# The first FFN tile's loads placed in the last grid pair, and the w_ada sums four steps later

### Which function is being tuned?

```python
c_act = jax.nn.silu(c)
for l in range(DEPTH):                       # 2 layers
    mod = c_act @ w_ada[l] + b_ada[l]        # 1024 x 6144: six vectors of 1024
    sh1, sc1, g1, sh2, sc2, g2 = jnp.split(mod, 6, axis=-1)
    h = rmsnorm(x, norm_mix[l]) * (1.0 + sc1[:, None]) + sh1[:, None]
    z = h @ w_in[l]
    ...                                      # three token mixers: dilated attention (oa), pooling (ob), grid attention (oc)
    mix = jnp.concatenate([oa, ob, oc], axis=-1) @ w_out[l]
    x = x + g1[:, None] * mix
    h2 = rmsnorm(x, norm_ffn[l]) * (1.0 + sc2[:, None]) + sh2[:, None]
    gate, up = jnp.split(h2 @ w_ffn_in[l], 2, axis=-1)     # D_FF = 2816
    ffn = (jax.nn.silu(gate) * up) @ w_ffn_out[l]
    x = x + g2[:, None] * ffn
return rmsnorm(x, norm_final)
```

### What was edited?

The FFN stage's buffers are put in another order, so that `wout_sb`, the first x buffer, `mxs`, two of the three FFN weight buffers, `A2b` and `sh2b` fill just the 64 KB of `hT`. Their first loads are issued in the mixer loop, from `PAIR_AT[5] + 2` on, once the last Q and K units have read `hT`. The x and FFN weight buffers are counted from each layer's first tile, so that a layer always begins with buffer 0. The pool units go by block of tokens, not by block of channels. In layer 0's FFN stage, `next_ada` moves from the steps j = 1, 3, ..., 15 to j = 5, 7, ..., 19, and `ada_sum` and `mod_piece` from steps 19 and 20 to the end of the steps; the loads of `stgF` stay at j = 0, 2, ..., 14.

```diff
-    pool = [(cb, t2) for cb in range(2) for t2 in range(4)]
+    pool = [(cb, t2) for t2 in range(4) for cb in range(2)]
...
     place[0] = base
+    wout_sb = sb("wout_sb", [128, 8, D_], BF16)
+    xt3s = [sb("xt3_0", [128, 4, D_], F32)]
+    mxs = sb("mxs", [128, 8, 512], BF16)
+    wis = [sb("wis%d" % i, [128, 2, 8, 256], BF16) for i in range(2)]
     A2b = sb("A2b", [128, D_], F32)
     sh2b = sb("sh2b", [128, D_], F32)
+    assert place[0] <= base + 2 * 8 * S_
...
+                if s == PAIR_AT[5] + 2:
+                    e.wait_ge(s_un, UT[(l, "QK", 5, 1, 3)]["n"] + 1)
+                    e.wait_ge(s_wos, 16 * 8 * (l + 1))
+                    e.dma_start(out=wout_sb[:, :, :], in_=wout_scr[l].rearrange("(k p) n -> p k n", p=128)).then_inc(s_wout, 16)
+                    load_x3(0)
+                    e.wait_ge(s_mst, 16 * STORE_NO[(l, 5)])
+                    e.dma_start(out=sh2b[:, :], in_=mods_scr[l, 3].partition_broadcast(128)).then_inc(s_f2b, 16)
+                    e.dma_start(out=A2b[:, :], in_=mods_scr[l, 4].partition_broadcast(128)).then_inc(s_f2b, 16)
+                if s == PAIR_AT[5] + 16:
+
+                    e.wait_ge(s_mo[0], 16 * (12 * l + 11))
+                    e.wait_ge(s_mo[1], 16 * (12 * l + 10))
+                    for i in range(2):
+                        e.wait_ge(s_po[i], 16 * (4 * l + 1))
+                    load_mix(0)
+                if s == NCH - 1:
+                    e.wait_ge(s_wic, 16 * 32 * (l + 1))
+                    load_wi(0)
+                    load_wi(1)
...
-            load_mix(0)
-            load_x3(0)
-            e.wait_ge(s_mst, 16 * STORE_NO[(l, 5)])
-            e.dma_start(out=sh2b[:, :], in_=mods_scr[l, 3].partition_broadcast(128)).then_inc(s_f2b, 16)
-            e.dma_start(out=A2b[:, :], in_=mods_scr[l, 4].partition_broadcast(128)).then_inc(s_f2b, 16)
-            for n in range(3):
-                load_wi(n)
+            load_wi(2)
...
-                    if l == 0 and 1 <= tt <= 6 and j == 19:
-                        ada_sum(tt)
+                if l == 0 and 1 <= tt <= 6:
+                    ada_sum(tt)
...
                     if l == 0 and 1 <= tt <= 6:
-                        if j % 2 == 1 and j < 16:
-                            next_ada(8 * (tt - 1) + j // 2)
-                        if j == 20:
-                            e.wait_ge(s_adp, tt)
-                            mod_piece(1, tt - 1, pb[7])
+                        if j % 2 == 1 and 5 <= j < 21:
+                            next_ada(8 * (tt - 1) + (j - 5) // 2)
...
+                if l == 0 and 1 <= tt <= 6:
+                    e.wait_ge(s_adp, tt)
+                    mod_piece(1, tt - 1, pb[7])
```

More of the change, by code:

```diff
@@ L348, in build_nc @@
     junk3 = sb("junk3", [128, D_], BF16)
-    wout_sb = sb("wout_sb", [128, 8, D_], BF16)
-    xt3s = [sb("xt3_%d" % i, [128, 4, D_], F32) for i in range(3)]
-    mxs = sb("mxs", [128, 8, 512], BF16)
+    xt3s += [sb("xt3_%d" % i, [128, 4, D_], F32) for i in (1, 2)]
     h2f = sb("h2f", [128, D_], F32)
@@ L355, in build_nc @@
     actb = sb("actb", [128, NJ, 512], BF16)
-    wis = [sb("wis%d" % i, [128, 2, 8, 256], BF16) for i in range(3)]
+    wis.append(sb("wis2", [128, 2, 8, 256], BF16))
     wosb = sb("wosb", [128, NJ, D_], BF16)
@@ L452, in build_nc, with slot_uses @@
     SQ_AT = {4 * s + 7: s for s in range(4)}
-    def x3_count(t):
-        return t // 3 + 1
+    def slot_uses(l, n, per_layer):
+        return l * len(range(n % 3, per_layer, 3)) + n // 3 + 1
     def tile_rows(src, tt):
@@ L586, in load_v16, with load_wi, load_mix, load_x3 @@
                             e.dma_start(out=vt[32 * a:32 * a + 32, j], in_=v[a, j]).then_inc(sm, 16)
+            def load_wi(n):
+                if n >= 3:
+                    e.wait_ge(s_fi, l * 176 + 2 * (n - 2))
+                c0 = 256 * (n % 11)
+                for g in range(2):
+                    e.dma_start(out=wis[n % 3][:, g, :, :], in_=wi_scr[l, :, g * DFF + c0:g * DFF + c0 + 256].rearrange("(k p) c -> p k c", p=128)).then_inc(s_wi[n % 3], 16)
+            def load_mix(tt):
+                t = l * 8 + tt
+                if t >= 1:
+                    e.wait_ge(s_op, 8 * t)
+                e.dma_start(out=mxs[:, :, :], in_=mix_scr[:, :, tt * 512:(tt + 1) * 512].rearrange("k p n -> p k n")).then_inc(s_mx, 16)
+            def load_x3(tt):
+                t = l * 8 + tt
+                if tt >= 3:
+                    e.wait_ge(s_x3o[tt % 3], 128 * (slot_uses(l, tt, 8) - 1))
+                if tt == 2:
+                    e.wait_ge(s_wop, 22 * (l + 1))
+                for q in range(2):
+                    e.dma_start(out=xt3s[tt % 3][64 * q:64 * q + 64, :, :], in_=tile_rows(x_src, tt)[q]).then_inc(s_x3[tt % 3], 16)
             for i in range(4):
@@ L609, in sync_engine @@
                         e.wait_ge(s_ua, UT[(l,) + u]["cnt"])
-                        n = cb * 4 + t2
+                        n = 2 * t2 + cb
                         e.dma_start(out=mix_scr[3 + cb, :, t2 * 1024:(t2 + 1) * 1024], in_=po[n % 2][:, :]).then_inc(s_po[n % 2], 16)
@@ L658, in sync_engine @@
             stage_end()
[L661 to L675, removed]
             def load_ada(i):
@@ L682, in load_ada @@
                 e.dma_start(out=stgF[i % 2][:, :], in_=src).then_inc(s_fb[i % 2], 16)
[L684 to L693, removed]
+            xp = xt3s[2]
             def load_wfo(j):
@@ L731, in sync_engine @@
             for i in range(3):
-                e.wait_ge(s_x3o[i], 128 * sum(1 for t in range(8 * (l + 1)) if t % 3 == i))
+                e.wait_ge(s_x3o[i], 128 * (l + 1) * len(range(i, 8, 3)))
             stage_end()
@@ L819, in unit @@
                     for i in range(2):
-                        mm = e.matmul(pb[U["bank"] + i], lhsT=wpb[:, cb, :], rhs=pd[(cb * 4 + t2) % 2][:, i * 512:(i + 1) * 512], start=True, stop=True, skip_group_check=True)
+                        mm = e.matmul(pb[U["bank"] + i], lhsT=wpb[:, cb, :], rhs=pd[cb][:, i * 512:(i + 1) * 512], start=True, stop=True, skip_group_check=True)
                 mm.then_inc(s_un, 1)
@@ L1050, in ffn_in @@
                 n = t * 22 + j
-                N = n // 2
-                e.wait_ge(s_wi[N % 3], 32 * (N // 3 + 1))
+                N = n // 2 - l * 88
+                e.wait_ge(s_wi[N % 3], 32 * slot_uses(l, N, 88))
                 if j == 0:
@@ L1276, in x_squares @@
                     e.wait_ge(s_sq3, 4 * t + s)
-                e.activation(out=junk3[:, :], in_=xt3s[t % 3][:, s, :], func=AF.Square, accum_out=ssq[:, s:s + 1]).then_inc(s_sq3, 1)
+                e.activation(out=junk3[:, :], in_=xt3s[tt % 3][:, s, :], func=AF.Square, accum_out=ssq[:, s:s + 1]).then_inc(s_sq3, 1)
             def x_root(tt):
@@ L1315, in finish_row @@
                         e.wait_ge(s_y, n - 3)
-                    e.activation(out=junk3[:, :], in_=xt3s[t % 3][:, s, :], func=AF.Square, accum_out=ssqf[:, s:s + 1]).then_inc(s_sqf, 1)
+                    e.activation(out=junk3[:, :], in_=xt3s[tt % 3][:, s, :], func=AF.Square, accum_out=ssqf[:, s:s + 1]).then_inc(s_sqf, 1)
                     e.wait_ge(s_sqf, n + 1)
@@ L1326, in finish_row @@
                 for q in range(2):
-                    e.dma_start(out=tile_rows(x_dst, tt)[q][:, s, :], in_=xt3s[t % 3][64 * q:64 * q + 64, s, :]).then_inc(s_x3o[t % 3], 16)
+                    e.dma_start(out=tile_rows(x_dst, tt)[q][:, s, :], in_=xt3s[tt % 3][64 * q:64 * q + 64, s, :]).then_inc(s_x3o[tt % 3], 16)
             mix_squares(0, 0)
@@ L1478, in take @@
                     if n >= 2:
-                        e.wait_ge(s_un, UT[(l, "PW", (n - 2) // 4, (n - 2) % 4)]["n"] + 1)
+                        e.wait_ge(s_un, UT[(l, "PW", cb, t2 - 1)]["n"] + 1)
                     o = pd[n % 2]
@@ L1584, in wfo_row @@
                 J = l * 22 + j
-                xp = xt3s[(8 * l + 2) % 3]
+                xp = xt3s[2]
                 if j == 0:
@@ L1592, in proj @@
                 t = l * 8 + tt
-                xt = xt3s[t % 3]
+                xt = xt3s[tt % 3]
                 if q == 0:
                     e.wait_ge(s_rm, t + 1)
-                    e.wait_ge(s_x3[t % 3], 32 * x3_count(t))
+                    e.wait_ge(s_x3[tt % 3], 32 * slot_uses(l, tt, 8))
                 s, nh = divmod(q, 2)
@@ L1614, in h2_row @@
                     e.wait_ge(s_h2, n)
-                e.scalar_tensor_tensor(out=h2f[:, :], in0=xt3s[t % 3][:, s, :], scalar=rs[:, s:s + 1], in1=A2b[:, :], op0=ALU.mult, op1=ALU.mult).then_inc(s_h2f, 1)
+                e.scalar_tensor_tensor(out=h2f[:, :], in0=xt3s[tt % 3][:, s, :], scalar=rs[:, s:s + 1], in1=A2b[:, :], op0=ALU.mult, op1=ALU.mult).then_inc(s_h2f, 1)
                 e.wait_ge(s_h2f, n + 1)
@@ L1630, in ffn_add @@
                 s, nh = divmod(g, 2)
-                xs = xt3s[t % 3][:, s, nh * 512:(nh + 1) * 512]
+                xs = xt3s[tt % 3][:, s, nh * 512:(nh + 1) * 512]
                 e.wait_ge(s_fo, 8 * t + g + 1)
```

(2 more changed lines are left out.)

### What did one profiled run look like?

How to read it: one execution, slowest core, us unless ns; L and a number is a source line. 1 busy time by engine, 2 the same in 40 slices (tenths; PEclk the granted TensorE clock), 3 DMA queues, 4 the chain that set the end, 5 groups by cost and what they waited for, 6 DMA issues and landing times.

```text
span 4089.8 us, 55724 instructions; the slowest of 8 cores (4033.5 to 4089.8 us)
## 1 busy us (share of the span) xinstructions
PE 3390.9 (83%) x20322; PEld 1616.7 (40%) x20322; DVE 1667.6 (41%) x2270; ACT 1405.2 (34%) x1976; POOL 75.6 (2%) x139
## 2 busy tenths in 40 slices
PE   4878885758987988889996888877579999999999
PEld 2444442324443433334443444433234444444444
DVE  4355554546332342333412344545454433343332
ACT  3544453642211211112113555555523223322221
POOL 0000000000000000000000000000000000000000
PEclk9988887868998999999997999988689999999999
DMA  7745569657655465565435633272286554455333
GB/s 208 191 113 125 107 120 157 103 129 221 158 142 138 124 163 132 122 164 124 120 94 143 184 75 83 70 154 64 79 216 167 134 129 118 114 134 133 104 93 83
DMA packets 666761, 535.06 MB, mean 131 GB/s; under 512 B 198656, under 2 KB 596096, under 8 KB 666496
## 3 DMA queue, kind: packets, MB, share of 16 engines
q1 hardware_dynamic: 613904, 460.68, 42.5%
q0 software_dynamic: 42352, 37.24, 7.3%
q10 hardware_dynamic: 10240, 33.56, 3.3%
HBM read 488.91 MB, written 102.79 MB: 145 GB/s over the span
## 4 chain that ended last, share of the span: by engine, by line
PE 64%; DMA 10%; DVE 8%; ACT 7%; issue 7%; SPq 4%; another core or an unknown queue 0%; DVEq 0%; ACTq 0%; POOL 0%; POOLq 0%
PE psall L1061 26%; PE psall L1075 15%; PE psall L764 7%; DMA stgF<-w_ada 5%; PE psall L771 4%; PE psall L1033 4%; ACT SX L1219 2%; ACT lnd L1243 2%; DMA stg<-w_ada 1%; SPq L623 1%; DVE mixo L1574 1%; PE psall L971 1%; DVE vst L1456 1%; ACT lnd L1245 1%; DVE actb L1626 1%
## 5 line engine op out<-in xcount | busy, mean ns | idle before, releaser
L1061 PE MATMUL psall<-hT,wis 128*128 128x512 bf16 x5632 | 1292.7, 389 | 128.0 <-DVE actb L1626 125.0
L1061 PEld LDWEIGHTS psall<-hT,wis 128*128 128x128 bf16 x5632 | 557.4, 100 | 827.2 <-issue 205.0
L1075 PE MATMUL psall<-wosb,actb 128*128 128x512 bf16 x2816 | 641.0, 388 | 46.8 <-DVE actb L1626 38.9
L1219 ACT ACTIVATE SX<-psall 128x1024 bf16<-128x1024 f32 (+2 forms) x456 | 426.7, 959 | 459.1 <-PE psall L898 134.5
L1303 ACT ACTIVATE sil<-psall 128x512 f32<-128x512 f32 x352 | 210.0, 597 | 1081.9 <-PE psall L1061 1079.3
L1626 DVE TENSOR_TENSOR actb<-psall,sil 128x512 bf16<-128x512 f32 x352 | 242.3, 690 | 627.6 <-ACT sil L1303 627.6
L1075 PEld LDWEIGHTS psall<-wosb,actb 128*128 128x128 bf16 x2816 | 277.5, 100 | 385.6 <-issue 82.7
L764 PE MATMUL psall<-hT,wqk 128*128 128x512 bf16 x1536 | 390.5, 412 | 22.4 <-ACT SX L1219 12.6
L1033 PE MATMUL psall<-wout_sb,mxs 128*128 128x512 bf16 x1024 | 248.8, 388 | 13.4 <-DVE xt L1606 13.4
L764 PEld LDWEIGHTS psall<-hT,wqk 128*128 128x128 bf16 x1536 | 157.5, 105 | 221.5 <-issue 85.0
L771 PE MATMUL psall<-wT,hT 128*128 128x512 bf16 x1024 | 240.5, 385 | 2.7 <-ACT SX L1219 1.4
(11 more groups left out here) (118 smaller groups left out, 2641.6 us busy)
## 6 DMA issues: line engine op xcount, KB each, us to landing
wis<-wi_scr SPq DMA_DIRECT2D x352, 512.0 KB, 5.8
stg<-w_ada SPq DMA_DIRECT2D x48, 512.0 KB, 6.6
vu_scr<-vst SPq DMA_DIRECT2D x128, 192.0 KB, 2.0
stgF<-w_ada SPq DMA_DIRECT2D x48, 512.0 KB, 8.1
wi_scr<-w_ffn_in POOLq DMA_DIRECT2D x64, 352.0 KB, 7.3
xt<-w_ffn_out SPq DMA_DIRECT2D x44, 512.0 KB, 7.7
V<-vu_scr SPq DMA_DIRECT2D x108, 192.0 KB, 6.1
xt<-x SPq DMA_DIRECT2D x32, 512.0 KB, 6.5
```

Source lines behind the costliest of these rows:

```text
L1061: mm = e.matmul(pb[(j % 2) * 2 + gi], lhsT=wis[N % 3][:, gi, k, (j % 2) * 128:(j % 2) * 128 + 128], rhs=hT3[:, k, :], start=(k == 0), stop ...
L1075: mm = e.matmul(pb[4 + g % 2], lhsT=actb[:, j, s * 128:(s + 1) * 128], rhs=wosb[:, j, nh * 512:(nh + 1) * 512], start=(j == 0), stop=(j == ...
L1219: e.activation(out=SX[N % 4][:, :, 0:WDT[s]], in_=both[:, :, 0:WDT[s]], func=AF.Exp).then_inc(s_ex, 1)
```

### How long did it take before?

| what | before |
|---|---|
| time, median of 3 runs (lowest, highest) | 4111.46 us (4084.78, 4454.97) |
| the profiled execution's own time | 4091.39 us |
| its span, slowest core | 4089.8 us |
| spans of the eight cores | 4033.5 to 4089.8 us |
| granted TensorE clock, mean of a core | 0.913 to 0.919 |
| TensorE matmul busy | 3390.9 us (83%) |
| VectorE busy | 1667.6 us (41%) |
| ScalarE busy | 1405.2 us (34%) |
| DMA bytes, mean rate | 535.06 MB, 131 GB/s |

### What did the forecast say?

Loads bound the kernel around the first FFN tile, TensorE behind VectorE's w_ada waits in layer 0's tiles 1 to 6. 4091 - 165 (tiles) - 40 (boundaries) = 3886 us, put at 3895 us for tail and contention, range 3850 to 3965 us.

### Did it help?

Change in run time: -5.2%.

The changed kernel took 3886.15 us (median of 4 runs, lowest 3878.89) against 4162.01 us for the kernel before in the same comparison (median of 4 runs, lowest 4084.78). The ratio is 0.948, with a 95% interval of 0.940 to 0.956.

A forecast was written before the change was run, and what follows sets the result against it.

The forecast's parts named there:

- The wait, not the work: Layer 0, tiles 1 to 6: VectorE idled 268.2 us for w_ada rows, and TensorE is bound behind it.
- Two steps behind the load's issue: Layer 0's FFN tiles: VectorE sums a w_ada row two steps of j after its load is issued.
- four more steps are enough: Layer 0's w_ada sums: four steps later gives each load two pairs more, 17.3 us, so most waits go.
- The clean tile of 131.0 us: Layer 1's tile without w_ada rows, 131.0 us at clock 0.99, taken as base for layer 0's tiles 1 to 6.
- the 9 us that the prediction added for tail and contention: Whole kernel: the terms' sum of 3886 us was raised to 3895 us for the mixer's tail and more contention.
- the 1.7 us for `ada_sum`: Layer 0, tiles 1 to 6: the sum over partitions (1.68 us) stays in each tile's time.
- the 3 us for late w_ada rows: Layer 0, tiles 1 to 6: about 3 us a tile remain for the slowest w_ada loads.
- The boundary: Start of each FFN stage: loads run during the last grid pair, saving about 20 us per layer, 40 in all.
- A few us for the mixer's tail: Mixer's tail: the early loads may cost it a few us.
- The strongest way to the other side: Shortened tiles: full DMA engines keep w_ada rows late, only some 60 us won, 4035 us; within 2%, chance 0.05.
- the reordered pool units move nothing: Pool units, now reordered: they move nothing on the chain.

### Why was the prediction right in time, and where its steps were not?

**The main cause.** In tiles 1 to 6 of layer 0, VectorE wanted each row of w_ada just as its load was issued. It waited for rows 312.9 us in all, the gated products behind the sums came late, and TensorE stood still for want of them (125.0 us ahead of `ffn_in`), then ran on at a lower clock. With the sums four steps later (and the sum over partitions at the end of the steps), and nothing else changed, VectorE's waits fell to 19.8 us, those tiles went from 983.0 to 809.7 us and the kernel from a span of 4089.8 to 3924.5 us. The whole change took the span to 3877.3 us. The rest of it, some 20 us at the start of each FFN stage, came from loading the first tile's data during the last grid pair.

**The wait, not the work: right.** When the sums were left where they were and read a resident row, while all of w_ada was still loaded, the tiles went to 835.7 us. So neither VectorE's 1.3 us for a sum nor w_ada's traffic was the main cost; the wait for the data was.

**"Two steps behind the load's issue": wrong.** The prediction took the distance from the step numbers. In the trace it was next to nothing: one load was issued at 1102.33 us, and VectorE was ready for its row at 1103.75 us. SyncE issues a load only after a weight block that waits for the `ffn_in` of the very step behind whose product the row is summed. The mean wait says the same, 312.9 us over 45 waits or 7.0 us, of a median landing of 8.1 us; had there been two steps of 3.45 us, it would have been about 1 us. That four more steps are enough, which the prediction concluded, held all the same: four steps of 3.45 us and two projections of 1.73 us are the 17.3 us of the prediction; measured from issue to sum it was 16.5 us for one row, as the load also waits until the sum before the last has left its buffer. That is more than most landings (median 8.5 us, maximum 18.4 us), and VectorE's waits fell to 22.3 us.

**The clean tile of 131.0 us: wrong, and the size came out by luck.** The forecast was 131.0 + 1.7 + 3 = 136 us for a tile and about 165 us saved in six (983 - 816 is 167); measured were 134.8 us and 174.0 us. But 131.0 us was the length of a window that hadn't been cut at the tiles' bounds. From the first `ffn_in` of one tile to that of the next, layer 1 of the kernel before shows:

```profile
3146.28:3282.65 136.37, 132.30 (x649) 60.65 (x648) 53.06 (x66) 39.02 (x62) 0.00 (x0) 0.99 0.48 124
3282.65:3419.44 136.79, 132.31 (x650) 60.68 (x648) 53.05 (x66) 39.03 (x62) 0.00 (x0) 0.99 0.48 124
3419.44:3555.87 136.43, 132.30 (x650) 60.66 (x648) 53.08 (x66) 39.03 (x62) 0.00 (x0) 0.99 0.48 124
```

The count gives it away: 648 weight loads in a tile, and 623 in the window of 131.0 us. With 136.5 us the same sum gives 141.2 us for a tile, 136 us saved in six and, with the 9 us that the prediction added for tail and contention, a time of about 3924 us, inside the range but 38 us too high. The other terms were too high as well, by some 6 us a tile; the tile taken 5.5 us too short made up for them, and that is luck. First, layer 1's tile isn't clean: it carries the final norm (ScalarE is busy 39.0 us in it, in a tile of layer 0 30.3 us), and ahead of its third step `ffn_in` pauses for 1.6 to 2.0 us, in which TensorE waits for ScalarE's squares and for a gated product, where in a tile of layer 0 of the changed kernel the same pause is 0.35 us. Second, the 1.7 us for `ada_sum` did not stay: behind the last step it runs while TensorE would wait for the last gated product before `ffn_out`. TensorE's idle time there, over the whole kernel, was 38.9 us with `ada_sum` between the steps, with early loads or without, and 28.7 us with the sums moved alone, 10.2 us less, which is about 6 x 1.68 us. The two lines, before and with the sums moved alone:

```profile
L1075 PE MATMUL psall<-wosb,actb 128*128 128x512 bf16 x2816 | 641.0, 388 | 46.8 <-DVE actb L1626 38.9
L1075 PE MATMUL psall<-wosb,actb 128*128 128x512 bf16 x2816 | 638.0, 387 | 36.6 <-DVE actb L1626 28.7
```

Third, the 3 us for late w_ada rows: TensorE's wait for VectorE's products ahead of `ffn_in` was 5.3 us in the whole changed kernel, and that for late weight blocks 4.2 us, together 1.6 us for each of the six tiles.

**The clock's share was in the comparison.** Taking the price from whole tiles and not from VectorE's waits counted it in. Of the 173.3 us that moving the sums alone took off, 125.6 us were TensorE's idle time and 47.7 us the same matmuls run faster, at a granted clock of 0.99 after 0.93. The Trainium skill, page "TensorE: Matmul & The Clock Gate", Part 1, says that "the default state is throttled, and activity releases the throttle"; this trace agrees, as the clock rose where the pauses went.

**The boundary: right.** The forecast was 20 us for each layer, from landings of x of 20.81 and 26.39 us, less some 5 us of row sums and barrier hidden behind them. Measured were 18.4 and 22.9 us, with the loads moved alone 19.0 and 24.2 us; by the means of the eight cores 17.8 and 18.3 us, a little under the forecast. VectorE's work from the projection to the first `ffn_in` stayed at 34 to 35 us, as forecast. x isn't slow by itself: issued after the barrier but without the output weights, the mixer outputs and two weight blocks beside it, it landed in 13 us, and cost 8.0 and 7.2 us of the boundaries. Whether the loads ahead of it in the queue or those behind it had delayed it more stays open.

**What was allowed for and came small.** A few us for the mixer's tail: the other stages together were 3 us longer, less than single cores differ, and the DMA share in the last 90 us of layer 0's mixers rose from 0.25 to 0.65. The strongest way to the other side, that w_ada would still come late once casts, weights and x crowd the shorter tiles, didn't happen: the six tiles ran at 166 GB/s and a DMA share of 0.66, after 137 GB/s and 0.54, while the boundary of the kernel before had shown 227 GB/s. That the reordered pool units move nothing was not tried by itself; they were part of the run with the loads moved alone.

### What carries over to other kernels?

When an engine that feeds the bottleneck also does side work on streamed data, read the distance between a load's issue and its use from the timeline, not from step numbers (a load queued behind another's wait is issued late), and make it as long as the slow landings: here four more steps, 17.3 us with their projections, took the kernel's span down by 4% without moving a load. When such a wait is priced by a stretch without it, cut the stretch at the same two instructions and compare the counts. At a stage boundary, ask first what stands in the DMA queues beside the load that is waited for: moving the others away gave more than half of the gain.

### What did the runs show of the hardware?

With the pauses gone, TensorE's granted clock was 1.00 as a mean over 809 us of dense matmuls, with all eight cores at work (0.98 to 1.00 on each of them from 1100 to 1850 us); the chain shows 16 matmuls of 512 columns in 3.47 us, 217 ns each, the upper of the clock's two levels, 2.4 GHz. Before, sixteen of them took 5.30 us in seven places of the chain, as after the pause for a w_ada row that ended at 1090.70 us; the granted clock over these sixteen was 0.68. The same pause did not always have the same price: ahead of `ffn_out` TensorE idled 2.9 to 3.3 us in each of these tiles of the kernel before, and the 44 matmuls after it took 9.66 us in one of them, 12.61 us in another and 11.34 us in the rest. The two windows below follow the pauses of tiles 1 and 2, each of 2.9 us; the granted clock is 1.00 in the first and 0.85 in the second:

```profile
1191.97:1201.63 9.66, 9.66 (x48) 4.45 (x49) 7.78 (x7) 0.00 (x0) 0.00 (x0) 1.00 0.75 218
1367.51:1378.85 11.34, 11.34 (x47) 4.90 (x48) 7.78 (x7) 0.00 (x0) 0.00 (x0) 0.85 0.65 181
```

And a transfer's landing time said little about its size alone: from the issue of its first half the same 2 MB of x took 13.8 us when about half a megabyte of other data moved meanwhile, and 26.2 us when it was about 4 MB, at nearly the same DMA share (0.92 and 0.93).
